# Sharing a bank between pairs of w_ada quarters, giving them three buffers, and moving some vector work in a hybrid decoder layer

## The diff under test

Quarters no longer take a bank of the rotation: both quarters of a pair go into bank 5, side by side, and VectorE reads them after the second. The loads have three buffers in rotation, the third made from the sample's h tile, widened for it and then sharing room with the sample's bias; quarter 4 is loaded before the rounds, and each load then waits for the quarter three places back. In the set-up, the second group's squares move ahead of ScalarE's second value step, its reciprocal root ahead of GpSimd's second, its scaling ahead of VectorE's second. In the rounds, the scaling of a group's last two tiles moves from the end of one round to the next, behind the masking of the scores; the sample's value rows and the scaling for the second FFN norm ("B") move from the end of round 20 into round 21.

```diff
-        adq_at = [...] + [(xS_b, Gbc1_b)[n % 2] for n in range(14)]
+        adq_at = [...] + [(xS_b, Gbc1_b, hSb[:])[n % 3] for n in range(14)]
...
+            elif nm == "adq":
+                fills[key] = ([5], [bank_drain.get(5)] if key[2] % 2 == 0 else [])
+                bank_drain[5] = e_mq.by(second_of_pair(*key[1:]) + (0,))
+                continue
...
             def quarter(sec, q):                       # VectorE
-                e.wait_ge(*e_adq.by((sec, q)))
+                e.wait_ge(*e_adq.by(second_of_pair(sec, q)))
...
             spatial_values(1)                          # ScalarE
+            norm_squares("1")
             spatial_values(2)
-            norm_squares("1")
...
             i_.then_inc(*e_suD.at("bias"))             # VectorE
+            scale("1")
             stats(2)
             normed_values(2)
...
             stats(3)
             normed_values(3)
-            scale("1")
...
                     masked(m)
                     mixed(m)
+                if r == 2 and s < 5:
+                    scale(NORM_OF_SLOT[s], range(2, 4))
                 if v is not None:
                     scan(*gh)
...
                 for u in units[0:1]:
                     product(u)
                 if R == 21:
+                    value_rows(0)
                     mask_keys(0)
                 for j in seqs[0:1]:
                     sequence(j)
                 if m is not None:
                     state(m)
+                if R == 21:
+                    scale("B")
...
-                    if r == 1:
-                        scale(NORM_OF_SLOT[s], range(2, 4))
-                if R in (19, 20):
+                if R == 19:
                     value_rows(v)
-                if R == 20:
-                    scale("B")
...
             for i in (1, 2, 3, 4):                     # GpSimd
-                if i == 3:
+                if i == 2:
                     norm_rstd("1")
                 value_rstd(i)
                 value_gain(i)
...
+                else:
+                    load_quarter(4)
...
                 if 8 <= R <= 13:
-                    for n in range(4 + 2 * (R - 8), 6 + 2 * (R - 8)):
-                        e.wait_ge(*e_adq.by(QUARTERS[n - 2]))
+                    for n in range(5 + 2 * (R - 8), min(7 + 2 * (R - 8), 16)):
+                        e.wait_ge(*e_adq.by(QUARTERS[n - 3]))
                         load_quarter(n)
```

More of the change, by code:

```diff
@@ L202, in build_nc @@
         hT = T("hT", [128, 2, 8, 512], BF16)
-        hS = T("hS", [128, 8, 128], BF16)
+        hSb = T("hSb", [128, 2048], BF16)
         qk = [T("qk%d" % k, [128, 5120], BF16) for k in range(2)]
@@ L219, in build_nc @@
         lng = T("lng", [128, 512], F32); lnb = T("lnb", [128, 512], F32)
-        Bias = T("Bias", [128, 2, 512], F32)
+        Bias = T("Bias", [128, 512], F32)
         wsT = T("wsT", [128, 2, 512], BF16)
@@ L252, in build_nc @@
         ktm = [lng[:].bitcast(BF16)[:, k * 512:(k + 1) * 512] for k in range(2)]
-        hS_f = hS[:].rearrange("p k n -> p (k n)")
+        hS_f = hSb[:, 0:1024]
+        hS = hS_f.rearrange("p (k n) -> p k n", k=8)
+        BiasS = hSb[:, 1024:2048].bitcast(F32)
         ktok_of = lambda i: ktok[:] if i else hS_f[:, 0:512]
@@ L263, in build_nc @@
         ada_at = {2: wO[:, 0:4096], 3: wO[:, 4096:8192], 0: qk[1][:, 0:4096], 1: hT1_f}
-        adq_at = [qk[1][:, 0:2048], qk[1][:, 2048:4096]] + [(xS_b, Gbc1_b)[n % 2] for n in range(14)]
+        adq_at = [qk[1][:, 0:2048], qk[1][:, 2048:4096]] + [(xS_b, Gbc1_b, hSb[:])[n % 3] for n in range(14)]
         vS = xS_b.rearrange("p (a n) -> p a n", a=4)
@@ L310, in build_nc @@
         l_ada = [Ev("ld_ada%d" % sec, range(2), 16) for sec in range(2)]
-        l_adq = [Ev("ld_adq%d" % k, [q for n, q in enumerate(QUARTERS) if n % 4 == k], 16) for k in range(4)]
+        l_adq = [Ev("ld_adq%d" % k, [q for n, q in enumerate(QUARTERS) if n % 5 == k], 16) for k in range(5)]
         WP = [(F_, 0), (Q_, 0), (F_, 1), (Q_, 1), I_, V_, U_, G_]
@@ L378, in build_nc @@
                   "adq": lambda sec, k: e_mq.by((sec, k, 0))}
+        second_of_pair = lambda sec, k: (sec, k - k % 2 + 1)
         count = [0, 0, 0]
@@ L465, in quarter @@
                 n = QUARTERS.index((sec, k))
-                e.wait_ge(*l_adq[n % 4].by((sec, k)))
+                e.wait_ge(*l_adq[n % 5].by((sec, k)))
                 w = adq_at[n].rearrange("p (k n) -> p k n", k=8)
                 for jj in range(2):
-                    i_ = project(out[:, jj * 17:(jj + 1) * 17], lambda kc: w[:, kc, jj * 128:(jj + 1) * 128], lambda kc: scT[:, kc, :])
+                    i_ = project(out[:, (2 * (k % 2) + jj) * 17:(2 * (k % 2) + jj + 1) * 17], lambda kc: w[:, kc, jj * 128:(jj + 1) * 128], lambda kc: scT[:, kc, :])
                 i_.then_inc(*e_adq.at((sec, k)))
@@ L680, in pe_program @@
                     e.wait_ge(*e_suD.by("bias"))
-                    e.matmul(out, lhsT=Rep8[:], rhs=Bias[0:8, 0, :], start=True, stop=True).then_inc(*e_suP.at("biasS"))
+                    e.matmul(out, lhsT=Rep8[:], rhs=Bias[0:8, :], start=True, stop=True).then_inc(*e_suP.at("biasS"))
                 elif nm == "seq":
@@ L1023, in quarter @@
                 dst = Gs[:, k, 2 * q:2 * q + 2, :]
-                e.wait_ge(*e_adq.by((sec, q)))
-                e.tensor_tensor(out=dst, in0=bank(b_of("adq", sec, q))[:, 0:34].rearrange("p (j s) -> p j s", s=17),
+                e.wait_ge(*e_adq.by(second_of_pair(sec, q)))
+                e.tensor_tensor(out=dst, in0=bank(b_of("adq", sec, q))[:, q % 2 * 34:q % 2 * 34 + 34].rearrange("p (j s) -> p j s", s=17),
                                 in1=bc(colv[:, R_BADA + sec * 8 + 2 * q:R_BADA + sec * 8 + 2 * q + 2], [[1, 2], [0, 17]]), op=ALU.add).then_inc(*e_mq.at((sec, q, 0)))
@@ L1109, in mixed @@
                     e.wait_ge(*e_ob.by(before(i)))
-                e.tensor_tensor(out=mxb[:], in0=bank(b_of("spt", i)), in1=Bias[:, 1 if i == 0 else 0, :], op=ALU.add).then_inc(*e_mx.at(i))
+                e.tensor_tensor(out=mxb[:], in0=bank(b_of("spt", i)), in1=BiasS if i == 0 else Bias[:], op=ALU.add).then_inc(*e_mx.at(i))
             def state(i):
@@ L1231, in dve_program @@
             for h in range(4):
-                i_ = e.tensor_scalar(out=Bias[:, 0, h * 128:(h + 1) * 128], in0=lnb[:, h * 128:(h + 1) * 128], scalar1=rowsum[:, h:h + 1],
+                i_ = e.tensor_scalar(out=Bias[:, h * 128:(h + 1) * 128], in0=lnb[:, h * 128:(h + 1) * 128], scalar1=rowsum[:, h:h + 1],
                                      scalar2=colv[:, R_BS + h:R_BS + h + 1], op0=ALU.mult, op1=ALU.add)
             i_.then_inc(*e_suD.at("bias"))
+            scale("1")
             stats(2)
@@ L1305, in dve_program @@
                     e.wait_ge(*e_suP.by("biasS"))
-                    e.tensor_copy(out=Bias[:, 1, :], in_=bank(b_of("biasS"))).then_inc(*e_suD.at("biasS"))
+                    e.tensor_copy(out=BiasS, in_=bank(b_of("biasS"))).then_inc(*e_suD.at("biasS"))
                     masked(0)
@@ L1347, in load_quarter @@
                 c0 = sec * D + k * 256
-                e.dma_start(out=adq_at[n].rearrange("p (k n) -> p k n", k=8), in_=wada_v[:, :, c0:c0 + 256]).then_inc(*l_adq[n % 4].at((sec, k)))
+                e.dma_start(out=adq_at[n].rearrange("p (k n) -> p k n", k=8), in_=wada_v[:, :, c0:c0 + 256]).then_inc(*l_adq[n % 5].at((sec, k)))
             for ch in (2, 3, 0, 1):
```

## What the kernel has to compute

```python
def decoder_layer(x, c, s0, lb, w_ada, ...):
    mod = (silu(c) @ w_ada + b_ada)[:, None, :]          # w_ada: 1024 x 6144
    sh1, sc1, g1, sh2, sc2, g2 = split(mod, 6, axis=-1)
    h = rmsnorm(x, norm_pre_mix) * (1 + sc1) + sh1
    zq, zf, zi, zg, zu, zv = split(h @ w_in, ...)        # six parts of 512
    oa, s_new = hgrn2_mixer(zq, zf, zi, zg, lb, gnorm_w, s0)    # gated linear recurrence
    ob, v_rows = chunk_mlp_mixer(zu, zv, ln_v_g, ln_v_b, w_spatial, b_spatial)
    m = concatenate([oa, ob], -1) @ w_out
    x = x + g1 * rmsnorm(m, norm_post_mix)
    h2 = rmsnorm(x, norm_pre_ffn) * (1 + sc2) + sh2
    f = (silu(h2 @ w_gate) * (h2 @ w_up)) @ w_down       # d_ff 2816
    return x + g2 * rmsnorm(f, norm_post_ffn), s_new, v_rows
```

## Baseline

| | us |
|---|---|
| median of three runs (978.57 to 1005.17) | 980.04 |
| profiled execution, its own time | 983.67 |
| its span, slowest of eight cores (965.4 to 982.0) | 982.0 |
| TensorE busy | 853.8 (87%) |
| VectorE busy | 398.6 (41%) |
| GpSimd busy | 428.6 (44%) |
| ScalarE busy | 312.1 (32%) |

### Its profile

One profiled execution on the slowest core, in us unless ns is written; L12 is line 12 of the kernel. 1 busy time (PEld: TensorE's weight loads), 2 busy tenths in 40 slices (PEclk: granted clock), 3 DMA queues, 4 the chain that ended last, 5 costly groups with the idle time before them and its releaser, 6 DMA issues.

```text
span 982.0 us, 15921 instructions; the slowest of 8 cores (965.4 to 982.0 us)
## 1 busy us (share of the span) xinstructions
PE 853.8 (87%) x5104; PEld 437.0 (45%) x5104; DVE 398.6 (41%) x617; ACT 312.1 (32%) x647; POOL 428.6 (44%) x490
## 2 busy tenths in 40 slices
PE   0478888978998995789798999999999999999995
PEld 0433544534554452444343443444455555554442
DVE  1176477856877867356531321111221221120111
ACT  3114554443456444444223411123221211111010
POOL 3236467767778778334243452133322222201323
PEclk9989899988999998699999999999999999999998
DMA  9999954775551146868939999925248666711232
GB/s 177 154 153 192 193 113 72 130 144 87 87 194 44 44 140 105 132 151 131 211 77 216 137 157 140 92 87 193 86 86 86 65 65 66 70 17 43 101 113 86
DMA packets 158161, 113.89 MB, mean 116 GB/s; under 512 B 94577, under 2 KB 140785, under 8 KB 158082
## 3 DMA queue, kind: packets, MB, share of 16 engines
q0 software_dynamic: 124848, 49.82, 46.2%
q1 hardware_dynamic: 33234, 63.06, 19.9%
HBM read 139.86 MB, written 22.81 MB: 166 GB/s over the span
## 4 chain that ended last, share of the span: by engine, by line
PE 49%; DMA 19%; issue 10%; POOL 8%; DVE 8%; ACT 4%; POOLq 1%; DVEq 0%; ACTq 0%; SPq 0%
PE pp L449 30%; PE pp L617 15%; DMA wI<-w_in 4%; DMA Gbc<-w_ada 4%; DMA tb<-w_gate 3%; DMA qk<-w_up 2%; ACT junk L712 2%; PE pp L639 2%; DMA xa<-xp 2%; POOL xr L1475 2%; DMA qk<-w_gate 2%; PE pp L480 1%; DVE xa L1010 1%; DMA Gbc<-s 1%; DVE mt L1183 1%
## 5 line engine op out<-in xcount | busy, mean ns | idle before, releaser
L449 PE MATMUL pp<-hT,qk 128*128 128x512 bf16 x880 | 202.7, 384 | 12.0 <-DVE scm L1099 7.3
L449 PEld LDWEIGHTS pp<-hT,qk 128*128 128x128 bf16 x880 | 85.1, 99 | 113.7 <-issue 21.5
L449 PE MATMUL pp<-wI,hT 128*128 128x512 bf16 x512 | 117.4, 384 | 9.3 <-DMA wI<-w_in 6.2
L1183 DVE SCALAR_TENSOR_TENSOR mt<-pp,rm,Gbc 128x1024 f32<-128x1024 f32 x34 | 43.5, 1279 | 154.0 <-POOL rm L1362 154.0
L712 ACT ACTIVATE junk<-pp 128x128 bf16<-128x128 f32 (+1 forms) x102 | 53.7, 526 | 159.1 <-PE pp L617 136.3
L1475 POOL TENSOR_TENSOR xr<-mt,xr 128x1024 f32<-128x1024 f32 x34 | 81.1, 2386 | 48.7 <-DVE mt L1183 48.7
L1360 POOL TENSOR_SCALAR rm<-ssm 128x1 f32<-128x1 f32 x34 | 7.8, 228 | 206.0 <-ACT junk L712 206.0
L1213 DVE TENSOR_TENSOR wI<-Pi,pp 128x512 bf16<-128x512 f32 x45 | 31.0, 689 | 139.4 <-ACT Pi L862 139.4
L1213 DVE TENSOR_TENSOR wI<-Pb,pp 128x512 bf16<-128x512 f32 x43 | 29.6, 688 | 135.8 <-ACT Pb L862 135.8
L449 PEld LDWEIGHTS pp<-wI,hT 128*128 128x128 bf16 x512 | 49.7, 99 | 70.2 <-issue 15.0
L1497 POOL DMA_DIRECT2D qk<-w_gate x33 | 29.9, 907 | 114.3 <-PE pp L449 113.7
(11 more groups left out here) (253 smaller groups left out, 1321.4 us busy)
## 6 DMA issues: line engine op xcount, KB each, us to landing
x1d<-xr SPq DMA_DIRECT2D x17, 512.0 KB, 3.2
xr<-x1d SPq DMA_DIRECT2D x17, 512.0 KB, 3.2
qk<-w_gate POOLq DMA_DIRECT2D x33, 256.0 KB, 7.7
xa<-xp SPq DMA_DIRECT2D x16, 512.0 KB, 12.3
xr<-xp SPq DMA_DIRECT2D x16, 512.0 KB, 9.9
xa<-x1d SPq DMA_DIRECT2D x16, 512.0 KB, 7.3
yp<-xr SPq DMA_DIRECT2D x16, 512.0 KB, 2.6
qk<-w_up POOLq DMA_DIRECT2D x22, 256.0 KB, 9.1
```

What stands on the lines that cost most here:

```text
L449: i_ = e.matmul(out, lhsT=lhs(kc), rhs=rhs(kc), start=(kc == 0), stop=(kc == 7))
L1183: e.scalar_tensor_tensor(out=mt[:], in0=pr[:, :], scalar=rm[:, 0:1], in1=Gbc[:, smp, :], op0=ALU.mult, op1=ALU.mult).then_inc(*e_mt.at((ki ...
```

## On the chip

New time over old: 0.9932, so faster.

The changed kernel took 974.15 us (median; before 980.3 us in the same comparison), a ratio of 0.9932 with a 95% interval of [0.9906, 0.9958]: faster by 0.7%, by that ratio 6.7 us. In some executions the cores of one die run slower at a lower clock throughout; the ratios leave these out, the medians do not. The forecast was 964.5 us. The profiled execution of the changed kernel took 977.38 us.

A forecast was written before the change was run, and what follows sets the result against it. TensorE was taken to bound the kernel, busy for 853.8 of 982.0 us. Gains of 7 + 4 + 2.5 + 5 - 1 = 17.5 us, less 2 us for new waits, gave 964.5 us, between 957 and 974.

The forecast's parts named there:

- A third buffer takes 7 us of waiting for quarters away: Rounds: a pair's second quarter, waited for 7.5 us, is issued first instead of second in its round; 7 us back.
- Bank 5 comes free earlier than the bank that VectorE empties late with its decayed queries, worth about 4 of 5.5 us: Rounds: quarters wait 5.5 us for a bank; bank 5 frees earlier, but the next projection waits for VectorE; about 4 back.
- The scaling of a group's last two tiles, moved behind the masking, gives 2.5 us: Rounds: the 3.4 us that outputs wait for masked scores should mostly go; 2.5 us back.
- In round 21, 5 of the 7.3 us of waiting for masked scores come back: Round 21, first up projection: its wait goes, but the first sequence needs the sample's later rows; 5 of 7.3 us back.
- The set-up loses 1 us: Set-up: the transposes' 4.32 us wait goes, but the scaling joins the chain of value steps; 1 us lost.
- The way to the other side: Set-up: squares wait for late rows, value steps behind them; some 12 us lost, loads still late, time 985 us.
- 2 us for waits that come up behind those removed: Whole kernel: 2 us taken off the summed gain for waits that appear behind the removed ones.

## Afterwards

### Why the prediction was wrong

The change made the kernel 0.7% faster, 974.15 us against 980.3 us (ratio 0.9932 [0.9906, 0.9958]), where 964.5 us were forecast. **Main cause: the two large waits went as forecast, but the rounds around the first of them became 7.1 us longer, where the sum had counted a gain.** On the mean of the eight cores, called the mean core here, rounds 11 and 12 became 9.1 us shorter without the wait for a quarter of w_ada, and round 21 7.0 us shorter with the sample's rows and the second FFN scaling moved into it; the sum had 7 + 5 us for these. For the other rounds it had 4 us (bank 5) + 2.5 us (late scaling) - 2 us (new waits) = 4.5 us of gain, and rounds 9, 10, 13 and 14 lost 7.1 us (4.9 us of it as more waiting of TensorE), mainly at GpSimd, VectorE and the input rows, which were hardly behind TensorE; round 8 gained 1.5 us, which the set-up lost. So most of what remains is the move in round 21: with that part alone undone, round 21 took 46.0 us instead of 39.4 us and the kernel 0.997 [0.9942, 0.9998] of the time before, and up to round 21 the changed order was only 1.3 and 2.7 us ahead in the two traces that have it whole.

The forecast's steps:

**A third buffer takes 7 us of waiting for quarters away.** Right. The wait of 7.5 us vanished and round 11 went from 26.6 to 19.2 us; no run went back to two buffers, so this is read from the trace. The sum had missed 1.7 us more, in round 12: behind the wait the clock had been down, with a granted clock of 0.88 over round 12 on the mean core before and 1.00 after. The windows of the kernel before, around the wait:

```profile
core 1: us, PE busy (x) PEld busy (x) DVE busy (x) ACT busy (x) POOL busy (x), PEclk, DMA share, GB/s
197.00:208.00 11.00, 4.93 (x49) 3.12 (x50) 0.72 (x2) 1.96 (x4) 4.95 (x4) 0.69 0.88 193
```

and of the changed one, at the end of round 11:

```profile
195.00:204.50 9.50, 9.50 (x79) 4.98 (x78) 7.62 (x14) 4.36 (x8) 6.10 (x8) 1.00 1.12 247
```

Before, TensorE was busy for 4.93 of 11 us at a granted clock of 0.69; in the changed kernel it was busy for all of 9.5 us at 1.00.

**Bank 5 comes free earlier than the bank that VectorE empties late with its decayed queries, worth about 4 of 5.5 us.** Wrong. In round 8 the wait fell from 1.54 to 0.61 us, but in round 13 it only changed its name, from 4.00 us for the decayed queries to 3.8 us for the attention output just ahead of them. VectorE's timeline of round 13, of the kernel before:

```profile
231.26 1.95 DVE L1053 TENSOR_TENSOR_SCAN Pb<-fb,vst 128x512 f32<-128x512 f32 x1 [5.70 <-ACT vst L769]
...
238.27 1.02 DVE L1131 SCALAR_TENSOR_TENSOR oab<-pp,ro,vx 128x128 bf16<-128x128 f32 x4
```

and after:

```profile
231.89 1.95 DVE L1060 TENSOR_TENSOR_SCAN Pb<-fb,vst 128x512 f32<-128x512 f32 x1 [7.47 <-ACT vst L776]
...
238.90 1.02 DVE L1138 SCALAR_TENSOR_TENSOR oab<-pp,ro,vx 128x128 bf16<-128x128 f32 x4
```

VectorE itself now waits 7.47 us for the chunk starts, which ScalarE takes from GpSimd's forget step (it writes the forget gate `fb`). GpSimd's timeline, of the changed kernel, shows what is ahead of that step:

```profile
224.45 2.35 POOL L1483 TENSOR_TENSOR xr<-mt,xr 128x1024 f32<-128x1024 f32 x1
226.74 0.99 POOL L1356 DMA_DIRECT2D hSb<-w_ada  x1
227.73 0.88 POOL L1356 DMA_DIRECT2D xS<-w_ada  x1
228.68 0.23 POOL L1368 TENSOR_SCALAR rp<-ssp 128x4 f32<-128x4 f32 x1
229.06 1.05 POOL L1370 TENSOR_TENSOR rp<-rp,nhalf 128x4 f32<-128x4 f32 x1
230.12 0.76 POOL L1407 TENSOR_SCALAR fb<-tb,AB 128x512 f32<-128x512 f32 x1
```

A residual, two load issues and a group's reciprocal root run without a gap. TensorE's earlier arrival turns into waiting for this row of work. In the seven traces with the change (the whole one and six with parts undone) the forget step of round 13 began 10.8 or 10.9 us after the round's start, 7.9 us before the change, and the round ended 10.9 us after it. Rounds 13 and 14 together took 45.0 to 47.1 us in them, against 43.1 us before. That GpSimd paces round 13 is read from the traces; no run took its work away.

**The scaling of a group's last two tiles, moved behind the masking, gives 2.5 us.** Wrong in sign for round 10. The masked scores come earlier, but the transposes of the same round need the scaled rows, and now wait for them. VectorE's timeline of the changed kernel:

```profile
163.72 0.68 DVE L1106 TENSOR_TENSOR scm<-pp,Mc 128x512 bf16<-128x512 f32 x1
164.32 0.67 DVE L1117 TENSOR_TENSOR mxb<-pp,Bias 128x512 f32<-128x512 f32 x1
164.91 3.11 DVE L1017 TENSOR_SCALAR xa<-xa,rp 128x1024 f32<-128x1024 f32 x2
```

With this scaling alone back at the end of the round before, two tiles took 1.73 us there and round 10 took 23.0 us instead of 25.1 us; round 14 took 24.7 us instead of 23.6 us, and the kernel 974.29 us, as with the whole change. The 3.11 us fall together with GpSimd's forget step, while the first half of the same group, earlier, took 1.41 us. The Trainium skill ("SBUF — State Buffer", Who interferes with whom) says that VectorE and GpSimd share a port pair as an exclusive lock. The longer time beside GpSimd agrees with it; no run here separates it.

**In round 21, 5 of the 7.3 us of waiting for masked scores come back.** Right in mechanism; the round became 7.0 us shorter on the mean core. TensorE's timeline of the changed kernel:

```profile
384.16 5.56 PE L456 MATMUL pp<-hT,qk 128*128 128x512 bf16 x16
...
394.86 0.25 PE L558 MATMUL pp<-qkS,lnb 128*128 128x8 bf16 x4 [4.92 <-ACT lnb L844]
...
396.75 4.40 PE L456 MATMUL pp<-wO,oabT 128*128 128x512 bf16 x16
```

The two waits of 7.27 and 2.81 us became one of 4.92 us, which is the 5 us; on the mean core TensorE's waits in the round fell from 14.5 to 9.5 us. The rest is speed: the output projection here had taken 5.55 us, and the granted clock over the round rose from 0.76 to 0.84.

**The set-up loses 1 us.** Right: its end moved by 1.5 us, and by 0.6 to 1.0 us in the three other traces with this set-up. The wait for the scaling became a wait behind the value steps, as forecast, though the scaling, counted as 4.06 us there, took 2.74 us at its new place. The way to the other side that the forecast named, 12 us lost here with the loads still late, did not come, and no row gives the 12 us: the squares waited 2.5 us for their rows on the core shown.

**2 us for waits that come up behind those removed.** This is the step that failed most: rounds 9, 10, 13 and 14 gave back 7.1 us. Round 9, 2.3 us longer, was in no term of the sum. ScalarE's timeline at its start, of the kernel before:

```profile
127.69 1.06 ACT L712 ACTIVATE junk<-xa 128x1024 bf16<-128x1024 f32 x1 [1.47 <-DMA xa<-xp]
...
130.26 0.59 ACT L795 ACTIVATE tg<-pp 128x512 f32<-128x512 f32 x1
```

and of the changed one:

```profile
129.43 1.06 ACT L719 ACTIVATE junk<-xa 128x1024 bf16<-128x1024 f32 x1 [2.17 <-DMA xa<-xp]
...
133.37 1.06 ACT L719 ACTIVATE junk<-xa 128x1024 bf16<-128x1024 f32 x1 [2.31 <-DMA xa<-xp]
...
134.43 0.58 ACT L802 ACTIVATE tg<-pp 128x512 f32<-128x512 f32 x1
```

ScalarE squares three of the third group's four row tiles ahead of the output gate's tanh (`tg`), in one fixed order. The rows were already waited for before. The last of them landed at 134.1 us instead of 130.0 us on the mean core, since the set-up issues its loads later and quarter 4 now goes out just ahead of them. Gate, values, GpSimd's loads and its forget step follow. In all eight traces round 9 ended 16.8 to 17.4 us after that forget step began:

| us, mean core | last rows landed | forget step | round 9's end |
|---|---|---|---|
| before | 130.0 | 136.7 | 154.1 |
| whole change | 134.1 | 139.8 | 156.6 |
| set-up as before | 132.1 | 138.1 | 154.9 |
| quarter 4 in round 8 | 132.2 | 139.0 | 156.4 |
| set-up, quarter 4 and late scaling undone | 130.6 | 138.1 | 155.1 |
| old rotation of the banks | 133.2 | 139.1 | 156.3 |
| late scaling at its old place | 133.9 | 139.4 | 156.2 |
| round 21 as before | 133.3 | 139.0 | 155.8 |

Each row but the first two has only the named part undone. The last three keep the set-up and quarter 4 as changed, so they show with the second row how far such times vary. So round 9's end follows the forget step, and the set-up order, undone, brings it 0.9 to 1.7 us forward. Quarter 4, loaded in round 8 and not before the rounds, costs GpSimd a third issue there (0.9 to 1.0 us each) that takes back what its rows win. Round 9 stayed at 26.6 us or more in every changed kernel, also where the rows came earlier, because round 8 then ended earlier; which part of its 2.3 us is the rows' and which is TensorE being early is not settled. That the new rotation of TensorE's four banks, which the quarters no longer take part in, is not the cause is shown: with the old one round 9 took 27.7 us.

With set-up, quarter 4 and late scaling undone together, round 10 ended 4.2 us earlier than with the whole change, and still the kernel's time was the same (ratio to before 0.9933 [0.9904, 0.9963]): half was gone by round 14. The 1.5 us that the rest behind round 21 lost are within what that stretch varies between executions (547.2 to 550.3 us).

### What to carry to other kernels

The waits of the busiest engine add up to a gain only where nothing else is close behind it; before counting a wait, look at the same stretch for how long each other engine idles and for what, and give back what the next of them needs. Work moved from one place of an engine's fixed order to another goes off one wait and onto the next consumer's: here the scaling left the scores and landed on the transposes. A load that is issued earlier pushes back the one that it now precedes: with quarter 4 out of the way the rows landed 1.9 us earlier (132.2 against 134.1 us). A row that was already waited for is where this costs.

### What the runs showed of the hardware that was not expected

The same wait cost TensorE clock on some cores and not on others, within one execution. In round 10 of the five traces with the scaling at its new place, TensorE waited three times in a row (1.48, 0.74 and 1.49 us on one core), and on all 40 cores the granted clock over the round fell below 1.00, to 0.93 on 25 and 0.87 on 15. In the two traces with that scaling back there was one wait of 3.13 us, and 7 of 16 cores stayed at 1.00, the other 9 fell to 0.93. The three waits are also longer in sum (3.7 to 3.9 us), so the runs do not show whether their number or their sum makes the difference. What the clock costs is in the transposes behind them: 16 took 1.92 us on a core that stayed at 1.00 and 3.16 us on one that fell, in the same kernel. Two kernels compared by one core each can differ by this alone.
